# Row staging of a state-space branch: fewer transfers, and later places for some of them

**Profile.** The page is one execution under the profiler, slowest core; times in us unless marked ns, Lnnn a source line. Parts: engine busy times, 40 slices in busy tenths (PEclk is TensorE's granted clock), DMA queues, the critical chain, the costliest instruction groups (busy, mean ns, idle before and its releaser), DMA issues.

```text
span 1412.7 us, 23724 instructions
## 1 busy us (share of the span) xinstructions
PE 1384.8 (98%) x9116; PEld 1186.1 (84%) x9116; DVE 950.6 (67%) x1297; ACT 690.3 (49%) x978; POOL 82.8 (6%) x88
## 2 busy tenths in 40 slices
PE   8988999999999999999999999999999999999998
PEld 7867888888888888887888888888888888888886
DVE  7968888889886779656655555555556554545454
ACT  5443545454554775435554444444545443333332
POOL 1800000000000000000122221000000000000001
PEclk9999999999999999999999999999999999999999
DMA  8657556665655677664665666556656566666663
GB/s 303 208 169 250 172 179 199 224 213 182 189 181 157 191 252 246 189 194 121 198 189 191 185 188 191 183 188 192 220 189 192 181 192 194 193 194 194 194 193 105
DMA packets 94322, 274.24 MB, mean 194 GB/s; under 512 B 16546, under 2 KB 26146, under 8 KB 93860
## 3 DMA queue, kind: packets, MB, share of 16 engines
q1 hardware_dynamic: 90708, 269.78, 60.8%
q10 hardware_dynamic: 3536, 3.38, 0.7%
HBM read 267.80 MB, written 5.31 MB: 193 GB/s over the span
## 4 chain that ended last, share of the span: by engine, by line
PE 81%; DVE 10%; SPq 4%; DMA 2%; issue 2%; ACT 1%; DVEq 0%; ACTq 0%
PE bank L1582 36%; PE bank L1584 18%; PE bank L1596 8%; PE bank L1597 8%; PE bank L1598 8%; DVE wlo L956 3%; DMA raw<-wstream 2%; SPq L324 1%; PE bank L1694 1%; ACT whi L555 1%; DVE sb L1245 1%; SPq L303 1%; DVE tmp L1131 1%; DVE scratch L982 1%; DVE sb L1256 1%
## 5 line engine op out<-in xcount | busy, mean ns | idle before, releaser
L956 DVE TENSOR_TENSOR wlo<-raw,whi 128x1024 fp32r<-128x1024 f32 x463 | 567.1, 1225 | 334.1 <-ACT whi L555 330.3
L555 ACT ACTIVATE whi<-raw 128x1024 fp32r<-128x1024 f32 x463 | 489.3, 1059 | 485.2 <-PE bank L1598 201.3
L1582 PE MATMUL bank<-act,whi 128*128 128x512 f32 x2304 | 585.7, 396 | 13.9 <-DVE wlo L956 9.2
L1582 PEld LDWEIGHTS bank<-act,whi 128*128 128x128 f32 x2304 | 413.6, 189 | 97.5 <-DVE wlo L956 8.2
L1584 PEld LDWEIGHTS bank<-act,wlo 128*128 128x128 f32 x2304 | 314.2, 190 | 22.7
L1584 PE MATMUL bank<-act,wlo 128*128 128x256 f32 x2304 | 321.0, 282 | 0.0
L1596 PE MATMUL bank<-whi,mid 128*128 128x512 f32 x352 | 136.9, 389 | 0.0
L1597 PE MATMUL bank<-wlo,mid 128*128 128x512 f32 x352 | 136.9, 389 | 0.0
L1598 PE MATMUL bank<-whi,mid 128*128 128x512 f32 x352 | 136.9, 389 | 0.0
L1596 PE MATMUL bank<-whi,act 128*128 128x512 f32 x192 | 76.6, 399 | 6.1 <-DVE wlo L956 6.1
L1596 PEld LDWEIGHTS bank<-whi,mid 128*128 128x128 f32 x352 | 66.1, 188 | 13.8
(11 more groups left out here) (174 smaller groups left out, 1072.5 us busy)
## 6 DMA issues: line engine op xcount, KB each, us to landing
raw<-wstream SPq DMA_DIRECT2D x463, 512.0 KB, 3.7
bt<-b_rows SPq DMA_DIRECT2D x8, 512.0 KB, 3.7
lrow<-lam_dram SPq DMA_DIRECT2D x96, 32.0 KB, 3.1
lnrow<-lnrows SPq DMA_DIRECT2D x3, 1024.0 KB, 7.2
xraw<-xT SPq DMA_DIRECT2D x8, 256.0 KB, 6.2
bs<-b_states SPq DMA_DIRECT2D x8, 256.0 KB, 4.4
bm<-bias SPq DMA_DIRECT2D x8, 256.0 KB, 6.3
tb<-lag_dram SPq DMA_DIRECT2D x32, 64.0 KB, 3.2
```

The lines of the kernel that those rows point to most:

```text
L555: act.activation(whi[:, c % SPL, :], raw[:, c % RAW, :], ACT.Copy).then_inc(hi_ready, 1)
L956: dve.tensor_tensor(wlo[:, c % SPL, :], raw[:, c % RAW, :], whi[:, c % SPL, :].bitcast(F32), ALU.subtract).then_inc(lo_ready, 1)
L1582: pe.matmul(bank[:, :], whi[:, s, i * P:(i + 1) * P], both, start=start and i == 0, stop=stop and i == kn - 1)
```

**Old kernel.**

- median of 3 runs: 1415.16 us (1414.29 to 1416.78)
- the profiled execution's own time: 1414.5 us
- its span: 1412.7 us
- PE busy: 1384.8 us (98%)
- DVE busy: 950.6 us (67%)
- ACT busy: 690.3 us (49%)
- chain that ended last: PE 81%, DVE 10%, SyncE's queue 4%, DMA 2%, issue 2%, ACT 1%
- weight loads (L297): 463 of 512 KB, median 3.7 us from issue to landing
- row transfers (L324): 96 of 32 KB, median 3.1 us from issue to landing

**Task.**

```python
lam_bar = jnp.exp(lam * dt)
b = lax.complex(b_re.astype(f32), b_im.astype(f32))
b_bar = ((lam_bar - 1.0) / lam)[..., None] * b
bu = jnp.einsum("blgc,gpc->blgp", u.astype(jnp.complex64), b_bar)
a = jnp.broadcast_to(lam_bar, bu.shape)
...
_, states = lax.associative_scan(combine, (a, bu), reverse=reverse, axis=1)
```

**Patch.** The DRAM copy of the powers and `lrow` are laid out so that one transfer stores both parts (real and imaginary) of a power, and one transfer reads a row for both group halves: 6 stores instead of 12, and 6 row transfers per head instead of 12, of twice the size. For head 1, `bt` and the rows are asked for at tiles 0 and 1 of the loop instead of at tiles 30 and 31 of the v stage, and the u transfers at tile 4 of head 0. For later heads `bt` and the rows are asked for from tile 6 on, one row to a tile, instead of from tile 3 on. In the v stage, both parts of `form_b(0)` and `table(0)` come one tile later. The products of `form_b` walk the new layout in runs of 64 elements.

```diff
--- before.py
+++ after.py
@@ -146,7 +146,7 @@
 
         tmp = at("tmp", [P, 2, 640], F32, 127)
         bs = at("bs", [P, 2, TILES, 32], F32, 132)
-        lrow = at("lrow", [P, 2, 2, 4, NS], F32, 134)
+        lrow = at("lrow", [P, 2, 4, 2, NS], F32, 134)
         cp = at("cp", [P, 2, 2, TILES, Q + 1, 32], F32, 138)
         wb = at("wb", [P, 2, TILES, NS], F32, 158)
         bt = at("bt", [P, 2, TILES, NS], F32, 162)
@@ -158,7 +158,7 @@
         sb = at("sb", [P, 2, 2, 4 * NB], F32, 183)
         lk = at("lk", [P, 2, Q + 1, GROUPS], F32, 187)
         lp = at("lp", [P, 2, Q, GROUPS], F32, 104)
-        lamT = at("lamT", [P, 2, 2, P], F32, 106)
+        lamT = at("lamT", [P, 2, 2, 2, NS], F32, 106)
         r4 = at("r4", [P, GROUPS], F32, 190)
         base = at("base", [P, GROUPS, BASE], F32, 190.25)
         pt = at("pt", [P, 4, 256], F32, 196.25)
@@ -189,7 +189,7 @@
         VB, YB, AB, WB = 3, 5, 6, 7
 
         u_dram = nc.dram_tensor("u_dram", [P, KS, T], F32, kind="Internal").ap()
-        lam_dram = nc.dram_tensor("lam_dram", [Q - 1, 2 * KS, 2, 2, 4, NS], F32, kind="Internal").ap()
+        lam_dram = nc.dram_tensor("lam_dram", [Q - 1, 2 * KS, 2, 4, 2 * NS], F32, kind="Internal").ap()
         lag_dram = nc.dram_tensor("lag_dram", [P, 7 * 32], F32, kind="Internal").ap()
         v_dram = nc.dram_tensor("v_dram", [T, NW], F32, kind="Internal").ap()
 
@@ -319,19 +319,17 @@
             def stage_rows(f, k):
 
                 d, j, n = ROWS_N[k]
+                row = lam_dram[n - 1, 2 * f + d, :, :, :].rearrange("g (o q) n -> g o (q n)", o=1)
+                sp.dma_start(lrow[j::Q, d, :, :, :].rearrange("p q r n -> p (q r n)"),
+                             row.to_broadcast([2, GC, 512])).then_inc(lrow_staged, 16)
+
+            def store_lam(n):
+
+                sp.wait_ge(lam_kept, 2)
+                o = (n - 1) % 2 * GROUPS
                 for g in range(2):
-                    row = lam_dram[n - 1, 2 * f + d:2 * f + d + 1, g, :, :, :].rearrange("o r q n -> o (r q n)")
-                    sp.dma_start(lrow[64 * g + j:64 * g + 64:Q, d, :, :, :].rearrange("p r q n -> p (r q n)"),
-                                 row.to_broadcast([GC, 512])).then_inc(lrow_staged, 16)
-
-            def store_lam(n):
-
-                sp.wait_ge(lam_kept, 2)
-                for r in range(2):
-                    for g in range(2):
-                        o = (n - 1) % 2 * GROUPS
-                        sp.dma_start(lam_dram[n - 1, :, g, r, :, :],
-                                     lamT[o:o + GROUPS, (n - 1) // 2, r, NS * g:NS * g + NS]).then_inc(lam_stored, 16)
+                    sp.dma_start(lam_dram[n - 1, :, g, :, :],
+                                 lamT[o:o + GROUPS, (n - 1) // 2, g, :, :].rearrange("p r n -> p (r n)")).then_inc(lam_stored, 16)
 
             def stage_bias(f):
 
@@ -373,42 +371,41 @@
                     store_lam(c - 23)
                 if c == 27:
                     sp.wait_ge(rows_set, 2)
-                    sp.wait_ge(lam_stored, 192)
+                    sp.wait_ge(lam_stored, 96)
                 if c in (27, 28):
                     for k in range(3 * (c - 27), 3 * (c - 27) + 3):
                         stage_rows(0, k)
-                if c == 30:
-                    sp.wait_ge(bp_prod, 2)
-                    stage_bt(1)
-                if c in (30, 31):
-                    for k in range(3 * (c - 30), 3 * (c - 30) + 3):
-                        stage_rows(1, k)
                 if c in (10, 12):
                     stage_bias((c - 10) // 2)
                 if c == 29:
                     sp.wait_ge(u_stored, 16 * KS)
                     stage_u(0)
-                if c == 30:
-                    stage_u(1)
 
             for f in range(HEADS):
                 for j in range(PER_F):
                     if j == 7:
                         stage_tb(f)
-                    if j == 4 and 1 <= f < KS - 1:
-                        sp.wait_ge(y_done, 2 * f - 1)
+                    if j == 4 and f < KS - 1:
+                        if f > 0:
+                            sp.wait_ge(y_done, 2 * f - 1)
                         stage_u(f + 1)
+                    if f == 0 and j == 0:
+                        sp.wait_ge(bp_prod, 2)
+                        stage_bt(1)
+                    if f == 0 and j < 2:
+                        for k in range(3 * j, 3 * j + 3):
+                            stage_rows(1, k)
                     if j == 4 and f + 2 < KS:
                         sp.wait_ge(c_prod, 4 * f + 4)
                         stage_c(f + 2)
                     if j == 5 and f + 1 < KS:
                         sp.wait_ge(w_round, f + 1)
                         stage_bs(f + 1)
-                    if j == 3 and f + 2 < KS:
+                    if j == 6 and f + 2 < KS:
                         sp.wait_ge(bp_prod, 2 * f + 4)
                         stage_bt(f + 2)
-                    if 3 <= j < 9 and f + 2 < KS:
-                        stage_rows(f + 2, j - 3)
+                    if 6 <= j < 12 and f + 2 < KS:
+                        stage_rows(f + 2, j - 6)
                     if j == 10 and 1 <= f < HEADS - 1:
                         sp.wait_ge(att_lo, f)
                         stage_bias(f + 1)
@@ -463,8 +460,8 @@
             pool.affine_select(out=ident[:, :], in_=ident[:, :], compare_op=ALU.not_equal, fill=1.0, base=0,
                                pattern=[[-1, P]], channel_multiplier=1).then_inc(const_step, 1)
 
-            pool.memset(lrow[:, :, 0, :, :], 1.0).then_inc(rows_set, 1)
-            pool.memset(lrow[:, :, 1, :, :], 0.0).then_inc(rows_set, 1)
+            pool.memset(lrow[:, :, :, 0, :], 1.0).then_inc(rows_set, 1)
+            pool.memset(lrow[:, :, :, 1, :], 0.0).then_inc(rows_set, 1)
             pool.memset(cp[:, :, :, :, :, :], 0.0).then_inc(zeroed, 1)
             pool.memset(rr[:, :, :], 0.0).then_inc(zeroed, 1)
             pool.memset(lnm[:, :, 7:8], 1.0).then_inc(ones_ready, 1)
@@ -570,7 +567,9 @@
                 act.wait_ge(lam_turned, 1)
                 v = ps[WB][:, :].rearrange("p (a r n) -> p a r n", a=2, r=2)
                 for r in range(2):
-                    act.activation(lamT[:, :, r, :], v[:, :, r, :], ACT.Copy, scale=(1.0, -1.0)[r]).then_inc(lam_kept, 1)
+                    act.activation(lamT[:, :, :, r, :], v[:, :, r, :].rearrange("p a (g n) -> p a g n", g=2), ACT.Copy,
+                                   scale=(1.0, -1.0)[r]).then_inc(lam_kept, 1)
+
             def spread_c(f):
 
                 act.wait_ge(c_formed, 2 * f + 2)
@@ -1115,20 +1114,19 @@
 
             def form_b(f, part):
 
-                br, bi = (bt[:, i:i + 1, :, :].rearrange("p r (d q) n -> p r d (q n)", d=2).to_broadcast([P, 2, 2, 256])
-                          for i in range(2))
-                rows = lrow[:, :, :, :, :].rearrange("p d r q n -> p r d (q n)")
+                br, bi = (bt[:, i:i + 1, :, :].to_broadcast([P, 2, TILES, NS]) for i in range(2))
+                rows = lrow[:, :, :, :, :].rearrange("p d q r n -> p r (d q) n")
                 first = pt[:, :, :].rearrange("p (r a) n -> p r (a n)", r=2)
                 w = wb[:, :, :, :].rearrange("p r t n -> p r (t n)")
                 if part == 0:
                     dve.wait_ge(bt_staged, 16 * f + 16)
                     dve.wait_ge(rows_set, 2)
-                    dve.wait_ge(lrow_staged, 192 * f + 192)
+                    dve.wait_ge(lrow_staged, 96 * f + 96)
                     dve.wait_ge(c_formed, max(2, 2 * f))
                     if f > 0:
                         dve.wait_ge(tab_ready, 2 * f)
-                    dve.tensor_tensor(pt[:, :, :].rearrange("p (r d) n -> p r d n", r=2), br, rows, ALU.mult).then_inc(bp_prod, 1)
-                    dve.tensor_tensor(tmp[:, :, 0:512].rearrange("p r (d n) -> p r d n", d=2), bi, rows[:, ::-1, :, :], ALU.mult).then_inc(bp_prod, 1)
+                    dve.tensor_tensor(pt[:, :, :].rearrange("p (r a) (b n) -> p r (a b) n", r=2, n=NS), br, rows, ALU.mult).then_inc(bp_prod, 1)
+                    dve.tensor_tensor(tmp[:, :, 0:512].rearrange("p r (t n) -> p r t n", n=NS), bi, rows[:, ::-1, :, :], ALU.mult).then_inc(bp_prod, 1)
                 else:
                     dve.wait_ge(bp_prod, 2 * f + 2)
                     if f > 0:
@@ -1210,9 +1208,9 @@
                 parameters(H_V + j)
                 if j in (8, 9):
                     form_c(0, j - 8)
-                if j in (11, 12):
-                    form_b(0, j - 11)
-                if j == 13:
+                if j in (12, 13):
+                    form_b(0, j - 12)
+                if j == 14:
                     table(0)
                 if j == 8 + LAG:
                     dve.wait_ge(w_used, H_V + 8)
```

More of the change, by code:

```diff
@@ L321, in stage_rows @@
                 d, j, n = ROWS_N[k]
-                for g in range(2):
-                    row = lam_dram[n - 1, 2 * f + d:2 * f + d + 1, g, :, :, :].rearrange("o r q n -> o (r q n)")
```

(14 more changed lines are left out.)

**After the run.** About level: a run takes 0.34% less time than it did.

The changed kernel takes 1410.15 us (median of 8 runs, 1409.83 to 1410.36), and the kernel before 1414.93 us beside it; the ratio is 0.9966, 95% interval 0.9957 to 0.9975. It is faster by 4.8 us, where 11.0 us were forecast, and lies outside the forecast range. The profiled execution took 1410.16 us, with a span of 1408.4 us.

What follows compares the result with a forecast made beforehand. TensorE was taken to bound the kernel nearly everywhere. Of 12.5 us lost, 0.5 and 1.3 stay, a gain of 10.7 us; with 0.3 us in later heads, 1415.2 - 11.0 = 1404.2 us, range 1401.5 to 1408.5.

Steps and rivals of the forecast that it cites:

- the worth of twelve fewer issues: SyncE's queue, end of v stage: twelve issues at 0.6 us bring head 0's rows about 7 us earlier, exceeding the 4.6 us wait.
- the starved stretch from 90 to 135 us: End of v stage, start of head loop: TensorE idles 9.1 us, low clock costs 3.4 us, together 12.5 us.
- the new places of head 1's transfers: Ahead of the last v loads: the 12 rows, bt and u of head 1 leave the starved stretch; no separate size.
- forming B of head 0 a tile later: End of v stage: B formed a tile later lets tile 28's split go ahead of it; no separate size.
- The cost of the low clock: First 15 us from 90 us: granted clock averages 0.77, costing 0.23 x 15 = 3.4 us, which should go.
- What stays at tile 31: Before tile 31: ScalarE waits for the later table, so about 0.5 us of the loss stays.
- The fifth tile of head 0: Fifth tile of head 0: about 1.3 us stays, as VectorE's scans run behind as in a later head.
- The later heads: Later heads: the load at tile 3 no longer waits behind bt, gaining 0.3 us in all; VectorE's backlog sets those stalls.

**Why the prediction was wrong.**

The forecast was 1404.2 us with a range of 1401.5 to 1408.5 us; measured were 1410.15 us. The direction was right, and the place; the size was not.

The step that failed is the worth of twelve fewer issues. The prediction priced a row transfer by its slot in SyncE's queue, about 0.6 us, and concluded that head 0's rows would come about 7 us earlier. It put the landing of a transfer at nothing new: that one of twice the size lands like the two it replaces, in about 3 us, was taken for granted. **The main cause of the missing gain is that a merged row transfer, whose source is 2 halves x 16 copies, keeps only about two of its packets under way at a time and lands 9 to 11 us after its issue.** In the changed kernel the 192 row packets of head 0 take 10.7 us with 1.9 under way on average and never more than 3; before the change they took 7.5 us, though their 12 issues were spread over 8 us, with 5.7 under way at a time. VectorE's wait for head 0's rows ends at 93.3 us, after 91.9 us before: 1.4 us later and not 7 us earlier. Head 1's rows are asked for only behind that and land 10.66 us after their issue, so that B of head 1 starts at 110.1 us, after 112.4 us before. Both landings lie on the chain of work that ended last.

The issues themselves moved less than forecast too: the last row of head 0 is issued at 84.02 us instead of 89.71 us, 5.7 us earlier. The queue now waits longer for the stores of the powers to land before it reads them back, after the change and before it (total us, times, longest us):

```profile
SPq L374 <- DMA lam_dram<-lamT: 3.3, 1, 3.3
```

```profile
SPq L376 <- DMA lam_dram<-lamT: 0.8, 1, 0.8
```

With number, size and place of the transfers unchanged and only the source's outer dimension set to 32 (one row is read for all 32 partitions), the rows land in 3.6 us and the kernel takes 1405.53 us, 10.1 us under the 1415.62 us of the kernel before beside it; with an outer dimension of 4 (four rows, 8 copies of each) it takes 1404.73 us, 10.3 us under. The ratio goes from 0.9966 to 0.9927, and the intervals are apart: that is 5.5 us that the changed kernel loses to its row transfers. Those runs put some powers in the wrong places, but they move the same bytes and do the same work. That they come near the 11.0 us forecast is in part luck. With the outer dimension of 4 TensorE's idle time from 90 to 135 us falls by 5.1 us and not by the 7.3 us forecast; 0.7 us less idle time from 60 to 90 us, which the forecast did not count, and 0.8 us from 135 to 400 us make up for some of it.

That two DMA engines carry such a transfer is inferred, as the trace names no engine. The Trainium skill's page "DMA: Bandwidth & Descriptors" states, in the section "Why a DMA increments its semaphore by 16 and not by 1", that a transfer is spread over the largest number of engines up to 16 that divides the slowest dimension (not of size 1) of both its sides, and, for a transfer that SyncE or ScalarE asks for, over the lowest-numbered ones. The traces agree with the first in order, though a count of packets is not a count of engines: 1.9 row packets at once for an outer dimension of 2, 2.5 for 4, and 6.0 and 6.8 for 16 and 32. They agree with the second as far as they can: head 1's six rows, in flight together, still kept to two or three packets at a time, as they would on the same engines. By that rule the forecast would have been worked out with 6 x 32 packets on two engines for each head.

The other steps:

- That the starved stretch from 90 to 135 us is where the gain lies is right. Of 9.1 us idle before, 7.4 are left in the changed kernel and 4.1 with rows from an outer dimension of 32; 1.8 were to be left.
- That the new places of head 1's transfers pay is right. With the wider transfers in the old places the kernel took 1416.11 us, no faster than before, and with the new places and two transfers for each row 1407.55 us. So the gain came with the places, and merging the rows likely cost about 2.4 us of it (the intervals of the two ratios overlap). Fewer issues seem to be worth something once rows land fast: six fast rows a head in the new places took 1404.73 and 1405.53 us, 2 to 3 us less than twelve, where the intervals overlap as well. The merging of the stores was in every one of these runs, so its own worth is not known.
- That forming B of head 0 a tile later lets the next split go ahead is right as a mechanism, but it was worth nothing here: with it undone alone the kernel took 1410.11 us. TensorE then stood once for 7.9 us instead of for 3.3 and 1.6 us, but that held VectorE up by only 0.4 us behind B of head 1, as late rows of head 1 held VectorE back nearly as long. What the later B is worth when rows land in 3.6 us was not tried.
- The cost of the low clock was mis-sized. The prediction took 0.23 x 15 = 3.4 us, but the granted clock was low for part of the wait too, where it costs nothing. In the kernel before it falls to 0.50, the lower of its two levels, at 94.18 us, 1.26 us before TensorE's wait of 4.6 us ends. Behind the wait 12 matmuls run 0.43 us apart instead of 0.23 us, which is 2.4 us. The two stretches (from and to, length, us; busy us and instructions of TensorE, of its weight loads, of VectorE, ScalarE and GpSimd; granted clock; DMA share; GB/s):

```profile
94.18:95.44 1.26, 0.00 (x0) 0.00 (x0) 1.26 (x3) 0.13 (x1) 0.00 (x0) 0.50 1.07 209
95.44:101.01 5.57, 5.57 (x13) 4.42 (x14) 5.52 (x10) 3.07 (x5) 0.00 (x0) 0.50 0.61 225
```

- What stays at tile 31, the last of the v stage, was forecast at 0.5 us. In the changed kernel TensorE waits 0.1 us there. Once the rows were fast it was a wait of 2.7 us (outer dimension 32) or 1.5 us (outer dimension 4), behind ScalarE's wait for the later table: mis-sized.
- The fifth tile of head 0 was forecast at 1.3 us; from 120 to 135 us TensorE idles 15 - 13.35 = 1.7 us in the changed kernel and 1.1 us with an outer dimension of 32. The later heads were forecast to give 0.3 us in all: from 135 to 400 us TensorE idles 3.9 us after 4.7 us, a gain of 0.8 us.

**What to carry to other kernels.**

Before merging transfers, look at the outermost dimension of both sides of the merged one: a transfer whose source begins with a dimension of 2 saved half the issues here and took three times as long to land. Slow row transfers also went with late large loads, so look at the landing times of the neighbours too (7.8 us in the changed kernel, 5.0 us with nothing but the row source changed). And a wait that is removed is worth only what the next wait in the chain allows: find the instruction that the chain runs through, here mostly B of head 1, and ask when the change lets it start.

**What was not expected of the hardware.**

- Slow rows delay full-size loads: from 75 to 115 us a 512 KB weight load landed in 7.8 us in the median with row sources of 2 x 16 (two rows, 16 copies of each), 5.8 us with 4 x 8, 5.2 us with 16 x 2 (32 distinct rows) and 5.0 us with 32 (32 copies of one row), where only the source differs; before the change, with other places too, it was 4.0 us.
- An outer dimension of 4 was enough: with 4 x 8 the rows of head 0 took 7.8 us from first packet to last, yet VectorE did not wait for them, and the kernel was no slower than with 32.
- After a wait of 7.9 us (the changed kernel with B of head 0 a tile earlier) the first 10 matmuls ran 0.43 us apart, after one of 4.6 us (before) the first 12, and after one of 3.2 us (row source 16 x 2) all 12 of the tile. After one of 3.3 us (the changed kernel) the first six kept 0.23 us, and the low clock came only then (at 99.05 us).
